# Expert weight loads: the second unit's first four steps as single chunks in any free slot, all later loads as pairs without the two lone slots

**Profile.** One profiled execution on the slowest core, in us unless ns is written; L12 is line 12 of the kernel. 1 busy time (PEld: TensorE's weight loads), 2 busy tenths in 40 slices (PEclk: granted clock), 3 DMA queues, 4 the chain that ended last, 5 costly groups with the idle time before them and its releaser, 6 DMA issues.

```text
span 1763.2 us, 21693 instructions
## 1 busy us (share of the span) xinstructions
PE 1627.8 (92%) x8392; PEld 983.6 (56%) x8392; DVE 750.8 (43%) x1182; ACT 439.6 (25%) x692; POOL 125.3 (7%) x151
## 2 busy tenths in 40 slices
PE   6999889999999999999999999999959897899776
PEld 2964678888878888876334443344413342344222
DVE  5577588777478886653222221122201120112012
ACT  3535554543445443342000000000000000000001
POOL 1942010000500000020000000000000000000000
PEclk8999999999999999999999999999989898999989
DMA  9634469885468877528999999999999999999995
GB/s 383 225 107 167 156 238 333 297 320 177 166 256 309 324 285 271 195 89 313 400 427 426 426 426 427 426 424 427 426 426 425 425 428 417 424 426 426 427 426 206
DMA packets 80891, 586.31 MB, mean 333 GB/s; under 512 B 9856, under 2 KB 11136, under 8 KB 48544
## 3 DMA queue, kind: packets, MB, share of 16 engines
q1 hardware_dynamic: 80800, 585.08, 83.0%
HBM read 584.00 MB, written 1.05 MB: 332 GB/s over the span
## 4 chain that ended last, share of the span: by engine, by line
PE 77%; DMA 15%; DVE 4%; issue 1%; SPq 1%; ACT 1%; DVEq 0%; ACTq 0%
PE psum L1327 23%; PE psum L1342 10%; DMA mraw<-dn_dram 4%; DMA mlast<-gu_dram 4%; PE psum L974 4%; PE psum L976 4%; PE psum L975 4%; PE psum L1092 3%; PE psum L1300 3%; PE psum L995 2%; PE psum L997 2%; PE psum L996 2%; PE psum L1355 2%; DMA araw<-ada_dram 2%; DMA mlast<-dn_dram 2%; PE psum L787 2%
## 5 line engine op out<-in xcount | busy, mean ns | idle before, releaser
L1327 PE MATMUL psum<-mraw,xsat 128*64 128x512 f32 (+2 forms) x1560 | 407.4, 628 | 50.7 <-DMA mraw<-gu_dram 25.9
L1327 PEld LDWEIGHTS psum<-mraw,xsat 128*64 128x64 f32 (+2 forms) x1560 | 136.6, 142 | 274.3 <-issue 273.7
L1342 PE MATMUL psum<-mraw,xsat 128*64 128x512 f32 (+2 forms) x664 | 181.1, 615 | 16.6 <-DMA mraw<-dn_dram 10.2
L1327 PE MATMUL psum<-mlast,xsat 128*64 128x512 f32 (+2 forms) x352 | 137.4, 614 | 11.7 <-DMA mraw<-gu_dram 11.7
L974 PE MATMUL psum<-wh,ah 128*128 128x512 f32 x352 | 139.4, 396 | 3.5 <-DVE al L2019 2.6
L1905 POOL TENSOR_TENSOR wl<-raw,wh 128x256 fp32r<-128x256 f32 x132 | 114.2, 902 | 366.3 <-DVE work L2046 216.8
L975 PE MATMUL psum<-wl,ah 128*128 128x512 f32 x352 | 137.3, 390 | 0.0
L976 PE MATMUL psum<-wh,al 128*128 128x512 f32 x352 | 137.3, 390 | 0.0
L2560 DVE TENSOR_TENSOR oacc<-psum,oacc 128x512 f32<-128x512 f32 x60 | 38.7, 686 | 218.0 <-PE psum L1355 218.0
L1342 PE MATMUL psum<-mlast,xsat 128*64 128x512 f32 (+2 forms) x320 | 122.0, 605 | 0.0
L2067 DVE TENSOR_TENSOR wl<-raw,wh 128x1024 fp32r<-128x1024 f32 x88 | 104.8, 1232 | 30.0 <-ACT wh L1609 29.9
(11 more groups left out here) (389 smaller groups left out, 2541.7 us busy)
## 6 DMA issues: line engine op xcount, KB each, us to landing
mraw<-gu_dram SPq DMA_DIRECT2D x83, 2048.0 KB, 21.8
mraw<-dn_dram SPq DMA_DIRECT2D x37, 2048.0 KB, 25.4
araw<-ada_dram SPq DMA_DIRECT2D x128, 512.0 KB, 4.8
raw<-ffa_dram SPq DMA_DIRECT2D x44, 1024.0 KB, 5.0
mlast<-gu_dram SPq DMA_DIRECT2D x20, 2048.0 KB, 20.6
mlast<-dn_dram SPq DMA_DIRECT2D x18, 2048.0 KB, 29.3
mraw<-gu_dram SPq DMA_DIRECT2D x29, 1024.0 KB, 16.2
raw<-ffb_dram SPq DMA_DIRECT2D x44, 512.0 KB, 5.2
```

Source lines behind the costliest of these rows:

```text
L1327: last = mm(ps[4 + n][a * w:(a + 1) * w, :], xs[:, k * P + a * w:k * P + (a + 1) * w], slot_columns(slot, n * 512), start=False, stop=(k = ...
L1342: last = mm(ps[n][a * w:(a + 1) * w, :], at[:, k * P + a * w:k * P + (a + 1) * w], slot_columns(slot, i * D + n * 512), start=(k == 0), st ...
```

**Starting point.**

| what | value |
|---|---|
| median of 3 runs (range) | 1765.15 us (1765.08 to 1770.49) |
| the profiled execution's own time, and its span | 1765.0 us, 1763.2 us |
| TensorE busy | 1627.8 us, 92% of the span |
| main DMA queue | 585.08 MB, 83.0% of 16 engines' span |
| chain that ended last | PE 77%, DMA 15%, DVE 4% |
| TensorE idle before the `L1327` product on `mraw` | 50.7 us, 25.9 of it on a transfer into `mraw` |
| DMA over the span in 40 slices (44 us each), tenths | 9634469885468877528999999999999999999995 |

**Computes.**

```python
def first_block(x, c, ctx, ...):      # adaLN, latent attention + short conv / Fourier mixer, SwiGLU
    ...
def moe_ffn(h, w_router, b_router, w_gu, b_gu, w_down, b_down):
    logits = (hf @ w_router + b_router).astype(jnp.float32)
    top_vals, top_idx = lax.top_k(logits, TOP_K)
    gates = jax.nn.softmax(top_vals, axis=-1)
    ...
    def expert_block(args):
        xb, e = args
        gu = xb @ w_gu[e] + b_gu[e]
        gate = jnp.minimum(gu[:, :D_EXPERT], SWIGLU_LIMIT)
        up = jnp.clip(gu[:, D_EXPERT:], -SWIGLU_LIMIT, SWIGLU_LIMIT)
        glu = gate * jax.nn.sigmoid(SWIGLU_ALPHA * gate)
        return ((up + 1.0) * glu) @ w_down[e] + b_down[e]
    ...
def second_block(x, ...):
    x = x + gt1 * parallel_mixer(...)
    x = x + gt2 * moe_ffn(rms_norm(x, g_ffn[l]) * (1.0 + sc2) + sh2, ...)
    return rms_norm(x, g_final)
```

**Change tried.** The loads of steps 0 to 3 of the second unit's "gu" (8 chunks) become singles, each into the slot that comes free first of all 18. Every later load is a pair over the eight pairs of slots, so slots 12 and 17 (the split one) are no longer used after that; the very last two steps are still loaded as singles. The waits are worked out by the same rule.

```diff
-PAIR_SLOTS, LONE_SLOTS = (0, 2, 4, 6, 8, 10, 13, 15), (12, SPLIT_SLOT)
-FIRST = GU_CH * len(STATIC)
+PAIR_SLOTS = (0, 2, 4, 6, 8, 10, 13, 15)
+FIRST, SINGLE_STEPS = GU_CH * len(STATIC), 4
...
-    lone = SLOT_ORDER[FIRST:]
...
+            if p == 0 and kind == "gu" and u == 1 and c < SINGLE_STEPS:
+                for a in range(len(UNITS[u])):
+                    slot = min(SLOT_ORDER, key=lambda q: free[q])
+                    load(p, (kind, u, c), a, slot, free[slot], False)
+                    free[slot] = ends[0]
+                continue
             if c % 2:
                 continue
...
                 wide = (kind, u, c) != ("dn", NU - 1, DN_CH - 2)
-                if max(free[q] for q in lone) <= max(free[q] for q in slots):
-                    slots, lone, wide = lone, LONE_SLOTS, False
                 if wide:
```

**After the run.** Run time went up by 0.65%.

| | before | after |
|---|---|---|
| median of 8 runs each | 1765.12 us | 1777.25 us |
| lowest to highest | 1761.69 to 1770.49 us | 1775.7 to 1782.79 us |
| profiled execution: span | 1763.2 us | 1776.1 us |

The ratio is 1.0065, 95% interval 1.0055 to 1.0076: the kernel became slower by 0.65%, about 11.5 us (the two medians lie 12.1 us apart). The number of bytes is the same (585.08 MB on the main queue in both).

A forecast was written before the change was run, and what follows sets the result against it. The transfer queue, at its full rate of 425 GB/s from about 880 to 1741 us, was taken to bound the kernel. Sum: 1765.15 + 4.9 (start) + 0.8 (16 slots instead of 18) = 1770.9 us, range 1767.5 to 1774.5.

The forecast's parts named there:

- The start: Start of the expert stage: later pairs wait for mates, two dry spells, two chunks behind at 883.6 us, 4.9 us lost.
- the term for the two slots: First blocks of the four-expert units: 16 slots instead of 18 may add a bubble, 0.8 us in the sum.
- What bounds the stage: From about 880 to 1741 us the transfer queue moves expert weights at full rate, 425 GB/s; the chain ends there.
- the hole at 836 us: Before, the queue runs dry around 836 us, 94 GB/s; after, eight early singles last until about 841 us and close it.
- The way to the other side: Early singles put the queue ahead, later pairs arrive before it drains: about 1760 us, not slower; chance of faster 0.07.

**Why the prediction was wrong.**

The direction was right and the size was half. A loss of 5.7 us was forecast, to 1770.9 us with a range up to 1774.5 us: 4.9 us at the start of the expert stage, and 0.8 us for the two slots that are no longer used. Measured were 1777.25 us, 12.1 us more than before. The start came out nearly as forecast; the term for the two slots was about a tenth of what it measured.

**The main cause.** Two of 18 chunk slots left out made the transfer queue run dry twice in the late half of the expert stage. Without the two slots and with everything else as before, the kernel took 0.40% longer (interval 0.27 to 0.53%, about 7 us). With the two slots put back into the changed kernel, its loss fell from 0.65% to 0.18%. The early single loads, the other half of the change, cost that 0.18%, about 3 us.

**What bounds the stage: right.** The weights pass one queue at 426 to 428 GB/s, and the chain still ends on its last transfer, 13 us later than before (1754.3 against 1741.2 us). TensorE was busy in every dry spell that was looked at, so the spell looks harmless where it lies; the loss appears later. From the first load that needed the ranking to the end of the program, TensorE was idle for 99.0 us, against 92.0 us before, and busy for 854.8 us, against 851.1 us, on the same 4030 recorded products, at a mean granted clock of 0.95 against 0.96.

**The start: right.** The prediction counted the waits of the schedule, found that the early singles fill the hole at 836 us, that they take one half of several pairs, and that later pairs then wait for their mates, with dry spells from 846.6 to 852.9 and from 862.8 to 868.8 us, and put the loss at 4.9 us. After the change the queue moved 428 GB/s at 834 to 838 us, 8 GB/s at 850 to 854 and none at 866 to 870 us; in rows of half a microsecond the spells last from about 849 to 854.5 and from 865 to 870 us. This execution began the stage 2.2 us later (its first load that needed the ranking went out at 822.3 us, against 820.1 us), so they lie within a microsecond of the forecast. In the 70 us after that load the queue moved 341 GB/s in the mean, against 368 before: 27 x 70 / 427.5 = 4.4 us. In the three other kernels with the early singles the same stretch lost 3.6 to 4.9 us, each compared with an execution in which TensorE's clock went the same way near 864 us. The timed cost of the early singles, with the two slots back in use, was 0.18% (0.08 to 0.28%), so the 4.9 us lie at the upper end of what was measured.

**The missing slots: the step that failed.** The prediction took 16 slots instead of 18 for "a bubble of about a microsecond in all", 0.8 us in the sum, at the first blocks of the four-expert units, and gave no working for it. The two late spells lost 9.6 us more than before: 5.4 against 1.0 us from 1440 to 1500 us, 5.5 against 0.3 us from 1560 to 1612 us. The term lacked the count of what one unit holds, and the time until the first of it is given back. Both spells belong to one unit, the second of the three with four experts; such a unit holds eight chunks for two steps, so four of its steps fill all 16 slots.

- Near 1475 us the slots filled up with the chunks of this unit's first four steps, as the one-expert units before it freed their pairs. Such a unit frees a pair only every 7 us, while a pair loads in 4.9 us: loads went out at 1463.64 and 1470.73 us, and the rate fell to 344 GB/s from 1468 to 1472 us. All 16 slots were then taken, and the next loads, from 1478.84 us on, had to wait for the end of the unit's first two steps: 172 GB/s from 1476 to 1480 us.
- Near 1590 us the unit's down products needed 16 chunks, which is all the slots there were. The first eight were in use and the other eight had landed, and the next load could go out only when the first two steps had ended, at 1592.44 us, 10.9 us after the load before it. The queue had been almost empty since about 1588.7 us (74 GB/s in the four microseconds from 1588). Before the change the gap between the loads at this place was almost as long, from 1571.97 to 1582.06 us, but the two slots outside the pairs had taken two more chunks, 4.9 us of transfer, and the queue moved 408 and 410 GB/s in the eight microseconds from 1576.

The count alone does not tell where a spell comes. The first and the last four-expert unit fill all 16 slots in the same way, and the queue stayed at 428 GB/s from 1280 to 1440 us and from 1612 to 1700 us. TensorE stood waiting there for 33 of the 160 us and 19 of the 88 us; that the queue had fallen too far behind to run dry fits this, but was not tested.

Nor did it count much that these two slots come free one at a time: with both put back, but held and freed together as one pair, the late stretches lost 0.6 and 1.5 us only, and the kernel took 0.26% more than before.

**Something was given back that the prediction left out.** In the stretches that are never dry the rate rose from 426.0 to 427.4 GB/s. Over the some 700 us of the stage that lie outside the start and the two late stretches, that is 700 x 1.4 / 427.4 = 2.3 us in favour of the change. So 4.4 us lost at the start and 9.6 us late, less 2.3 us, is 11.7 us, close to the 12.1 us between the medians. In the two profiled executions the time from the first load that needed the ranking to the end grew by 10.7 us (943.1 to 953.8 us), so the account is good to about a microsecond.

**The way to the other side** that the prediction named, the early singles leaving the queue ahead for good (about 1760 us), did not come: with the early singles kept and the two slots back in use the early dry spells were still there, and the kernel took 0.18% more than before, not less.

**What to carry to other kernels.**

Where a stage is bound by its transfers, count for every block boundary whether the queue has work until the next slot comes free: the slots that one block holds, those that have landed for the next, and the time until the first of them is released. A lead that is comfortable in the mean says little where the blocks change size; two slots of 18 that look like a leftover carried the queue over two places at which one block's chunks fill all the others. And do not take single slots out of pairs unless their mates come free at the same time: the mate stands idle meanwhile.

**What the runs showed of the hardware.**

- The rate of the queue depends a little on how the loads are cut. With 2 MiB pairs alone it was 427.4 GB/s from 890 to 1280 us, with the lone slots in use 426.0 GB/s, in the kernel before and in the one with the early singles kept and the two lone slots back; with the lone slots back only late it was 427.3 GB/s up to 1280 us and 426.3 GB/s from 1280 to 1440 us. A lone pair is a load of 1 MiB and two of 512 KiB; which of the two costs the rate was not separated. The Trainium skill ("DMA: Bandwidth & Descriptors", section "Bandwidth") has 425 GB/s for one transfer of 16 MB issued from another engine; the trace has much the same, 426 to 428 GB/s, for a queue of 1 and 2 MiB loads that is kept full.
- A queue that had run dry was not at its full rate at once. The rows of the kernel after, one microsecond each, from the issue of a pair at 1592.44 us:

```profile
1592.44:1593.44 1.00, 1.00 (x12) 0.26 (x8) 0.00 (x0) 0.27 (x1) 0.00 (x0) 1.00 0.18 41
1593.44:1594.44 1.00, 1.00 (x16) 0.31 (x12) 0.00 (x0) 0.00 (x0) 0.00 (x0) 1.00 1.36 246
1594.44:1595.44 1.00, 1.00 (x16) 0.34 (x12) 0.00 (x0) 0.00 (x0) 0.00 (x0) 1.00 0.61 229
1595.44:1596.44 1.00, 1.00 (x12) 0.26 (x8) 0.00 (x0) 0.00 (x0) 0.00 (x0) 1.00 1.00 426
```

The first three microseconds moved what 1.2 us at 427.5 GB/s would have, so 1.8 us were lost beyond the wait for the slot. The pairs issued at 853.57 and 869.28 us in the same trace, and at 835.42 us in the one before, lost 1.7 to 1.8 us in the same way.
